# Transposes of attention weights and LayerNorm rows by DMA instead of by TensorE

### Which function is being tuned?

```python
h = _layernorm(x) * (1.0 + scale1) + shift1
mix = _token_mixer(h, ...)      # h @ w_in; group A: attention, group B: gated recurrence; @ w_o
x = _layernorm(ALPHA * x + gate1 * mix, ln1_g, ln1_b)
h = _layernorm(x) * (1.0 + scale2) + shift2
x = _layernorm(ALPHA * x + gate2 * _swiglu(h, w_ffn_in, w_ffn_out), ln2_g, ln2_b)
# group A, per chunk of 64 frames, 16 heads of 64:
s = jnp.einsum('bhtd,bhjd->bhtj', qc, kb) * scale + bias
p = jax.nn.softmax(jnp.where(valid, s, -jnp.inf), axis=-1)
o = jnp.einsum('bhtj,bjhd->bthd', p, vb)
```

### What does the change do?

The transposes of `hrow` (tiles 8 to 15), of the exponentials `Pb` and of `h2row` are taken out of the TensorE program with their ScalarE copies out of PSUM. The sync engine issues DMA transposes for them, from SBUF to SBUF, in one fixed order among its loads and stores. The product with V for a tile moves to the step of the next tile, the transposes of its output one more step on and to another PSUM bank. Evacuations of K, Q and V for groups 1 to 3, and of J, move from VectorE to ScalarE. The diff, cut:

```diff
 def on_dve(name):
-    if name[0] in ("K", "Q", "J"):
+    if name[0] == "J" or (name[0] in ("K", "Q", "V") and name[1] > 0):
+        return False
+    if name[0] in ("K", "Q"):
         return name[-1] == 1
...
+        def h_turn(T):
+            s.wait_ge(v_ln.h, v_ln.at("b", T))
+            h_in.inc(s.dma_start_transpose(out=hT[T // 4][:, :, (T % 4) * 128:(T % 4 + 1) * 128], in_=hrow[:]), T, by=16)
...
+        def p_turn(ga, T, pair):
+            s.wait_ge(a_exp.h, a_exp.at(ga, T, 2 * pair + 1))
+            if T > 8 or ga > 0:
+                s.wait_ge(pe_o.h, pe_o.at("a", *((ga, T - 1) if T > 8 else (ga - 1, 15)), pair))
+            pt_in[pair].inc(s.dma_start_transpose(out=PTb[pair][:].rearrange("p h (j q) -> p (h j) q", q=128), in_=Pb[pair][:].rearrange("p h u -> p (h u)")),
+                            ga, T, by=16)
...
+        for ga in range(4):
+            for T in range(8, 16):
+                p_turn(ga, T, 0)
+                p_turn(ga, T, 1)
+            if ga < 2:
+                s.wait_ge(v_add.h, v_add.at(ga, 15, 1))
+                btab_load(ga + 2)
...
+        def h2_turn(T):
+            s.wait_ge(v_h2.h, v_h2.at("d", T))
+            h2_in[T % 2].inc(s.dma_start_transpose(out=h2T[:, :, T * 128:(T + 1) * 128], in_=h2row[T % 2][:]), T, by=16)
+
+        x1_store(0)
+        x1_store(1)
+        x1_store(2)
+        h2_turn(0)
+        h2_turn(1)
+        x1_store(3)
+        h2_turn(2)
+        h2_turn(3)
...
@@ p_v: the product with V
-            pe.wait_ge(a_pt.h, a_pt.at(ga, T, pair))
+            pe.wait_ge(pt_in[pair].h, pt_in[pair].at(ga, T))
...
@@ TensorE, one step of attention
                 piece(0)
                 if was is not None:
-                    p_v(*was, 1)
+                    p_v(*was, 0)
                 piece(1)
                 scores(ga, T, 1)
-                p_tr(ga, T, 0)
+                if was is not None and before_a(*was) is not None:
+                    o_tr(*before_a(*was))
                 piece(2)
-                p_v(ga, T, 0)
+                if was is not None:
+                    p_v(*was, 1)
                 piece(3)
                 if s < 7 or ga < 3:
                     scores(*((ga, T + 1) if s < 7 else (ga + 1, 8)), 0)
-                p_tr(ga, T, 1)
-                if was is not None:
-                    o_tr(*was)
...
@@ p_exp: ScalarE's exponential
             if was is not None:
-                a.wait_ge(pe_pt.h, pe_pt.at(*was, h // 2))
+                a.wait_ge(pt_in[h // 2].h, pt_in[h // 2].at(*was))
...
@@ TensorE, start of the feed-forward
-        pe.wait_ge(a_h2.h, a_h2.at(3, 1))
+        for T in range(4):
+            pe.wait_ge(h2_in[T % 2].h, h2_in[T % 2].at(T))
```

More of the change, by code:

```diff
@@ L314, in emit_program @@
     psb = [p.bitcast(BF16) for p in ps]
-    psP = H3[:].bitcast(BF16)[:, 0:2048].rearrange("p (b c) -> p b c", b=2)[:, :, 0:640]
     def sig(name):
@@ L347, in emit_program @@
     row_in = [sig("row_in%d" % i) for i in range(2)]
+    h_in = sig("h_in")
+    h2_in = [sig("h2_in%d" % i) for i in range(2)]
+    pt_in = [sig("pt_in%d" % i) for i in range(2)]
     o_out = [sig("o_out%d" % i) for i in range(2)]
@@ L354, in emit_program @@
     pe_s = sig("pe_s")
-    pe_pt = sig("pe_pt")
     pe_o = sig("pe_o")
@@ L368, in emit_program @@
     a_exp = sig("a_exp")
-    a_pt = sig("a_pt")
     a_oT = sig("a_oT")
@@ L374, in emit_program @@
     a_ss = sig("a_ss")
-    a_h2 = sig("a_h2")
     a_sg = sig("a_sg")
@@ L628, in sp_prog, with btab_load @@
         x_load(11)
[L629 to L639, removed]
+        def h_turn(T):
+            s.wait_ge(v_ln.h, v_ln.at("b", T))
+            h_in.inc(s.dma_start_transpose(out=hT[T // 4][:, :, (T % 4) * 128:(T % 4 + 1) * 128], in_=hrow[:]), T, by=16)
+        for T in range(8, 14):
+            h_turn(T)
+            if T in (8, 9):
+                x_load(T + 4)
+            elif T in (12, 13):
+                x_load(T + 2)
+        def btab_load(ga):
             for h in range(4):
                 btab_in[ga % 2][h].inc(s.dma_start(out=btab[ga % 2][:, h, :], in_=biasd[ga * 4 + h]), ga, by=16)
+        def p_turn(ga, T, pair):
[4 more added lines that the diff above has]
+                            ga, T, by=16)
+        s.wait_ge(pe_ds.h, pe_ds.at("h", 3, 1))
+        btab_load(0)
+        h_turn(14)
+        h_turn(15)
+        btab_load(1)
+        for ga in range(4):
[5 more added lines that the diff above has]
+                btab_load(ga + 2)
         s.wait_ge(a_mod.h, a_mod.at("T2"))
@@ L666, in sp_prog, with x1_store @@
         SH2_in.inc(s.dma_start(out=SH2bc[:], in_=mod_row(3)), "row", by=16)
-        for T in range(8):
+        def x1_store(T):
             s.wait_ge(v_x1.h, v_x1.at("b", T))
             x1_out[T].inc(s.dma_start(out=zscr[T * 128:(T + 1) * 128, :], in_=x1[T]), "x1", by=16)
+        def h2_turn(T):
[9 more added lines that the diff above has]
+        h2_turn(3)
+        x1_store(4)
+        x1_store(5)
+        h2_turn(4)
+        x1_store(6)
+        h2_turn(5)
+        x1_store(7)
+        h2_turn(6)
+        h2_turn(7)
         s.wait_ge(a_mod.h, a_mod.at("T3"))
@@ L727, in need_h @@
                 else:
-                    once(a_h, "x", T, 1)
+                    once(h_in, T)
         def unit(kind, *arg, lo=0, hi=16):
@@ L822, in pe_prog @@
                     x_chunk(0, c, *range(4))
[L824 to L835, removed]
         def k_tr(gr, tg):
@@ L890, in pe_prog @@
             unit("I", gr, 5)
-            if gr > 0:
-                ln_tr(6 + 2 * gr)
             unit("I", gr, 6)
             unit("I", gr, 7)
-            if gr > 0:
-                ln_tr(7 + 2 * gr)
         unit("K", 0, 1, 0)
@@ L909, in pe_prog @@
             unit("V", 0, T)
-        ln_tr(14)
         unit("Q", 0, 0, 0)
-        ln_tr(15)
         unit("Q", 0, 0, 1)
@@ L948, in scores @@
             pe_s.inc(mm, ga, T, pair)
-        def p_tr(ga, T, pair):
-            was = (ga, T) if pair == 1 else before_a(ga, T)
-            if was is not None:
[L953 to L960, removed]
         def p_v(ga, T, pair):
@@ L973, in p_v @@
                     pe.wait_ge(a_mod.h, a_mod.at("T1"))
-            elif before_a(ga, T) is not None:
-                pe.wait_ge(a_oT.h, a_oT.at("a", *before_a(ga, T)))
-            pe.wait_ge(a_pt.h, a_pt.at(ga, T, pair))
+            pe.wait_ge(pt_in[pair].h, pt_in[pair].at(ga, T))
             for hd in range(2):
@@ L984, in o_tr @@
             pe.wait_ge(v_on.h, v_on.at("onb", ga, T))
+            if before_a(ga, T) is not None:
+                pe.wait_ge(a_oT.h, a_oT.at("a", *before_a(ga, T)))
             for a2 in range(2):
-                mm = pe.transpose(psb[7][:, 512 + a2 * 128:512 + (a2 + 1) * 128], onb[T % 2][:, a2 * 128:(a2 + 1) * 128], ident_b[:])
+                mm = pe.transpose(psb[5][:, a2 * 128:(a2 + 1) * 128], onb[T % 2][:, a2 * 128:(a2 + 1) * 128], ident_b[:])
             pe_tr.inc(mm, "onb", ga, T)
@@ L1041, in ds_o @@
             pe.wait_ge(v_tok.h, v_tok.at("r", n, p))
-            pe.wait_ge(a_ev.h, a_ev.at("J", 8 + T8, 0))
-            pe.wait_ge(v_ev.h, v_ev.at("J", 8 + T8, 1))
+            pe.wait_ge(a_ev.h, a_ev.at("J", 8 + T8, 1))
             if not last_of_group(n, p):
@@ L1079, in pe_prog @@
             if n == 0:
-                p_v(3, 15, 1)
+                p_v(3, 15, 0)
+                o_tr(3, 14)
             if n >= 2:
@@ L1083, in pe_prog @@
             unit("F", gr, tg, 1)
+            if n == 0:
+                p_v(3, 15, 1)
             unit("QB", gr, tg, 0)
+            unit("QB", gr, tg, 1)
             if n == 0:
                 o_tr(3, 15)
-            unit("QB", gr, tg, 1)
             if n == 1:
@@ L1196, in pe_prog @@
         wo(3, 3)
[L1199 to L1207, removed]
         for nb in (1, 2):
@@ L1213, in pe_prog @@
         wo(3, 5)
-        h2_tr(0)
         wo(3, 6)
         wo(3, 7)
-        h2_tr(1)
         wo(0, 4)
@@ L1220, in pe_prog @@
         wo(0, 6)
-        h2_tr(2)
         wo(0, 7)
-        h2_tr(3)
-        pe.wait_ge(a_h2.h, a_h2.at(3, 1))
-        after = {2: 4, 3: 5, 4: 6, 5: 7}
+        for T in range(4):
+            pe.wait_ge(h2_in[T % 2].h, h2_in[T % 2].at(T))
         for n_, (j, th_) in enumerate(F1):
@@ L1237, in pe_prog @@
             if n_ == 6:
-                pe.wait_ge(a_h2.h, a_h2.at(7, 1))
+                for T in range(4, 8):
+                    pe.wait_ge(h2_in[T % 2].h, h2_in[T % 2].at(T))
             for part in range(2):
@@ L1242, in pe_prog @@
                 pe_unit.inc(mm, "f1", j, th_, "gu"[part])
-            if n_ in after:
-                h2_tr(after[n_])
             if ada_quarter(j, th_) is not None:
@@ L1346, in x_chunk @@
             a_h.inc(act(hT[tg][:, c, :], ps[chunk_bank(tg, c)], AF.Identity, scale=modfm[:, 16 + c:17 + c], bias=modfm[:, c:c + 1]), "xc", tg, c)
-        def h_half(T, hf):
-            a.wait_ge(pe_tr.h, pe_tr.at("hrow", T, hf))
```

(47 more changed lines are left out.)

### What does the profiler show before the change?

How to read it: one execution, slowest core, us unless ns; L and a number is a source line. 1 busy time by engine, 2 the same in 40 slices (tenths; PEclk the granted TensorE clock), 3 DMA queues, 4 the chain that set the end, 5 groups by cost and what they waited for, 6 DMA issues and landing times.

```text
span 1977.9 us, 32784 instructions; the slowest of 8 cores (1970.5 to 1977.9 us)
## 1 busy us (share of the span) xinstructions
PE 1808.6 (91%) x12284; PEld 987.0 (50%) x12284; DVE 846.3 (43%) x1419; ACT 602.1 (30%) x1225; POOL 177.3 (9%) x330
## 2 busy tenths in 40 slices
PE   0167999999999999998989999999999999999997
PEld 0154666575766566554444444444444444444443
DVE  2025664688888836665787000100100000023068
ACT  2025461566667646663346000000000000000000
POOL 2101010101010020100010100110000001000000
PEclk9978999999999999999999999999999999999999
DMA  9999643476846296649793695764554456775676
GB/s 194 167 207 214 129 95 75 71 124 105 154 75 99 44 155 102 98 77 213 235 180 117 107 149 86 123 105 71 107 85 65 68 82 111 160 155 116 120 196 208
DMA packets 67418, 249.38 MB, mean 126 GB/s; under 512 B 8032, under 2 KB 8512, under 8 KB 61888
## 3 DMA queue, kind: packets, MB, share of 16 engines
q0 software_dynamic: 46080, 167.79, 53.6%
q1 hardware_dynamic: 21184, 79.50, 12.5%
HBM read 391.91 MB, written 23.12 MB: 210 GB/s over the span
## 4 chain that ended last, share of the span: by engine, by line
PE 74%; DMA 12%; DVE 6%; issue 3%; ACT 3%; another core or an unknown queue 1%; SPq 1%; POOL 0%; DVEq 0%; ACTq 0%; POOLq 0%
PE pp_S L1241 15%; PE pp_ps L1241 15%; PE pp_ps L792 9%; PE pp_ps L788 8%; PE pp_S L1256 4%; PE pp_H L1256 4%; DMA sb_slot<-w_ada 4%; PE pp_ps L1256 3%; PE pp_S L788 2%; PE pp_S L792 2%; PE pp_H L959 2%; PE pp_S L947 2%; DMA sb_xb<-xs 2%; DMA sb_x1p<-xs 2%; DMA sb_half<-w_in 1%
## 5 line engine op out<-in xcount | busy, mean ns | idle before, releaser
L1241 PE MATMUL pp_S<-sb_h2T,sb_half 128*128 128x512 bf16 x1408 | 312.8, 380 | 6.6 <-ACT sb_h2T L1300 6.6
L1241 PE MATMUL pp_ps<-sb_h2T,sb_half 128*128 128x512 bf16 x1408 | 311.0, 379 | 0.0
L788 PE MATMUL pp_ps<-sb_hT,sb_half 128*128 128x512 bf16 x1104 | 254.8, 383 | 2.1 <-DVE sb_hT L1763 2.1
L1241 PEld LDWEIGHTS pp_S<-sb_h2T,sb_half 128*128 128x128 bf16 x1408 | 137.4, 98 | 171.8 <-issue 9.5
L1241 PEld LDWEIGHTS pp_ps<-sb_h2T,sb_half 128*128 128x128 bf16 x1408 | 136.9, 98 | 163.9
L788 PEld LDWEIGHTS pp_ps<-sb_hT,sb_half 128*128 128x128 bf16 x1104 | 104.9, 99 | 117.2 <-issue 6.8
L792 PE MATMUL pp_ps<-sb_half,sb_hT 128*128 128x256 bf16 x1344 | 160.2, 273 | 0.0
L2165 DVE TENSOR_TENSOR sb_actT<-sb_sgb,pp_S 128x512 bf16<-128x512 f32 x44 | 30.2, 687 | 261.4 <-PE pp_S L1241 261.4
L2165 DVE TENSOR_TENSOR sb_actT<-sb_sgb,pp_ps 128x512 bf16<-128x512 f32 x44 | 30.2, 687 | 260.9 <-PE pp_ps L1241 260.9
L792 PEld LDWEIGHTS pp_ps<-sb_half,sb_hT 128*128 128x128 bf16 x1344 | 128.6, 98 | 14.9
L1256 PE MATMUL pp_H<-sb_ringE,sb_actT 128*128 128x512 bf16 x528 | 129.5, 379 | 0.0
(11 more groups left out here) (212 smaller groups left out, 2352.8 us busy)
## 6 DMA issues: line engine op xcount, KB each, us to landing
sb_half<-w_f POOLq DMA_DIRECT2D x88, 512.0 KB, 12.7
sb_slot<-w_ada POOLq DMA_DIRECT2D x64, 512.0 KB, 16.4
sb_half<-w_in POOLq DMA_DIRECT2D x64, 512.0 KB, 16.1
sb_ringE<-w_f POOLq DMA_DIRECT2D x44, 512.0 KB, 10.1
sb_xb<-xs SPq DMA_DIRECT2D x16, 1024.0 KB, 18.7
sb_slot<-w_o POOLq DMA_DIRECT2D x20, 512.0 KB, 20.6
sb_adaR<-w_adam POOLq DMA_DIRECT2D x16, 512.0 KB, 10.2
sb_x1p<-xs SPq DMA_DIRECT2D x8, 1024.0 KB, 13.7
```

Of the source, the lines that this page charges most:

```text
L788: mm = pe.matmul(bank, w[:, kc, c0:c0 + 128], hT[tg][:, kc, :], start=kc == 0, stop=kc == 15)
L1241: mm = pe.matmul(ps[b_ + part], slot8[2 * i + part][:, kc, c0:c0 + 128], h2T[:, kc, th_ * 512:(th_ + 1) * 512], start=kc == 0, stop=kc == 15)
```

### What were the times without the change?

| what | before |
|---|---|
| time, median of 3 (lowest to highest) | 1978.65 us (1978.17 to 1979.08) |
| span of the profiled execution | 1977.9 us |
| TensorE, VectorE, ScalarE busy | 91%, 43%, 30% |
| first and last transpose of attention weights start | 361.0 and 693.0 us |
| TensorE transposes of `h2row` | x128, 9.2 us busy |
| ScalarE copies to `h2T` | x16, 15.5 us busy |
| weight queue's share of the 16 DMA engines, 400 to 720 us | 60.3% |
| 1 MB loads of x rows, issue to landing | 18.7 us |

### Faster or slower?

New time over old: 1.0815, so slower.

The kernel became slower: 2139.22 us (median of 4, 2135.86 to 2143.21) against 1978.41 us beside it, ratio 1.0815 with a 95% interval of 1.080 to 1.0831. The forecast was 1944 us. (Disturbed runs, in which one die is slower, are left out of all times and ratios here.)

A forecast was written before the change was run, and what follows sets the result against it. TensorE was taken to bound attention, with a second chain close behind. Savings of 32 (attention), 5 (first LayerNorm) and 3 (second) make 40, less about 5 for later weights: 1978.65 - 35 = 1944 us, range 1922 to 2020.

The forecast's parts named there:

- TensorE bounds attention and loses 47 us of transposes there: Attention: TensorE is busy 99.13 of 100 us; twenty transposes fewer a step save 1.5 us, 47 us for the stage.
- VectorE and ScalarE's chain stands behind it and leaves 32 us: Attention: single score buffer makes a chain of 8.7 to 9 us a step; 9.5 us expected, saving 32 us in all.
- A turn lands in an estimated 4 to 6 us, of which 7 would hide: Attention: each 320 KB transfer takes 4 to 6 us; up to about 7 us hides in a step of 9 us.
- path to the slow side: Attention: small pieces share engines with weights, a turn needs 10 us, a step 12, kernel near 2025 us; slower 0.31.
- The first LayerNorm gives 5 us: Before the first LayerNorm's projections: 128 transposes that kept TensorE about 9 us go, giving 5 us.
- The second LayerNorm gives 3 us net: Before the feed-forward: saved transposes, minus 8 us, against a longer wait behind 1 MB stores, plus 5 us.
- 5 us for weights that land later: Weight loads: later landing costs about 5 us, taken off the summed saving of 40 us.

### Why was the prediction wrong?

**The main cause.** In attention each DMA transpose, called a turn here, moves the 320 KB of one pair of heads in pieces of 256 bytes, 80 for each of the 16 DMA engines. While weight loads are in flight, an engine does one such piece for each weight packet (477 and 477 from 530 to 540 us, 0.335 us for one of each). The turns that held the stage up landed in 11 to 26 us instead of 3.4. Buffers for the exponentials and their transposes are single, so ScalarE and then TensorE stop: TensorE waited 124.8 us for the transposed attention weights, and attention went from 331.3 to 444.9 us. Three runs show it. With copies of the same bytes in rows of 2560 bytes attention took 350.3 us, with copies in pieces of 256 bytes 433.1 us, nothing transposed in either. With the transposes kept and the weight loads cut to an eighth it took 319.3 us. The attention part alone made the kernel 1.0593 times as long.

**TensorE bounds attention and loses 47 us of transposes there: right about the bound, too high as a saving.** It had 99.13 of 100 us before. Even with the weight loads cut to an eighth, its busy time fell only from 328.3 to 297.6 us, 31 us. The 47 us was the sum of the transposes' own busy time. Of the difference, part is the clock after short waits (granted 0.98 for the stage instead of 1.00); the rest was not separated.

**VectorE and ScalarE's chain stands behind it and leaves 32 us: mis-sized.** Nearly undisturbed, with the weight loads cut to an eighth, the stage gained 12 us. A step took 10.1 us (319.3 us over 31.5 steps) against 9.5 forecast and 10.5 before. TensorE's idle time was 22 us where it had been 3. The chain as it was summed has no term for the conditioning pieces that eight of the 32 steps carry, two runs of 0.78 to 0.94 us each, which write to the same PSUM tile as the scores; that they make up the difference was not tried.

**A turn lands in an estimated 4 to 6 us, of which 7 would hide: this is the step that failed.** The median was 4.4 us, so the estimate came true and did not help. A stage in which every turn must land within a step of about 9 us pays for each late one: the largest was 25.8 us, and 11 of 64 made ScalarE wait 129.6 us in all. The profile before had the warning: weights held the DMA engines for 60.3% of the time in bursts of 512 KB loads that took 12 to 18 us, and a turn in such a burst cannot count on the gaps. The prediction treated bursts as an average. Its path to the slow side named the right mechanism, small pieces sharing the engines with weights, but gave every turn 10 us, which made 2025 us, above the range's own end at 2020; the measured loss, 113.6 us in attention, is over twice the 48 us that it gave. The 10 us came from plain loads of the same size, and these are few pieces: eight loads were at most 1152 packets for 2.62 MB, 9 for each engine and load, where a turn has 80.

The Trainium skill, "DMA: Bandwidth & Descriptors", section "Queues, rings and completion order", says that each DMA engine goes round-robin between the queues it has work for, a packet at a time. The trace agrees: from 530 to 540 us the engines moved 477 small pieces and 477 weight packets. The Trainium skill, "Advanced Engine Details and Errata", section "X-Bar Transpose (TRN2)", says that transposing DMAs are as fast as regular ones. Against a plain copy in rows of 2560 bytes the trace does not agree: 3.3 against 2.4 us at their fastest, and 25.8 against 11.2 us at their slowest, beside weight loads; the measurement decides. Against plain copies in pieces of 256 bytes it comes near: attention took 444.9 us with turns and 433.1 us with these.

**The first LayerNorm gives 5 us: right in sign, and the near number is partly luck.** The time to the first scores fell from 356.3 to 346.7 us, 9.6 us. But with only the attention part of the change, and these rows transposed by TensorE as before, it was 350.1 us already, so about 3 us are left for the rows; why the rest came was not tried. Transposes and weights meet there too, but nothing has to have a row transposed within a step of 9 us, and TensorE waited 3.6 us for one.

**The second LayerNorm gives 3 us net: wrong in sign.** The wait before the feed-forward was forecast to grow by 5 us. TensorE now waited 69.1 us for transposed rows, and the stretch grew by 60.6 us. The first two turns fall into the loads of the first feed-forward weights and took 50.9 us at the longest. Such a turn has 128 pieces for each engine, an estimated 43 us at 0.335 us each. With this part alone in the kernel before, the whole was about 23 us slower, ratio 1.0119; with copies in pieces of 1024 bytes in place of its transposes, 5 us. A further 31 us on the slowest core, 20 on the mean of the eight, appear only in the whole change, with a store of x1 that took 31.8 us instead of 4.5; their cause stays open.

**5 us for weights that land later: not what happened.** No wait of TensorE for weights grew in attention; the loss was on the small transfers, not on the large ones.

### What carries over to other kernels?

Before putting a short DMA into a loop that must turn around in a few microseconds, look at which bursts share the engines with it, and price it by the burst, not by the median landing. Bytes are the wrong unit there: count pieces for each engine, and think of more buffers for the result, as many as the longest burst has steps (not tried here). TensorE work that looks avoidable can be the cheap choice, since its time is short and the same in every step.

### What did the runs show of the hardware?

- A transposing DMA from SBUF to SBUF shows in the trace as pieces of 256 bytes: 128 x 1280 bf16 landed in 3.3 us at best, 128 x 2048 bf16 in 4.3 us. The sync queue spent 1.35 us on issuing one, against 0.46 us for a row copy, and up to 14.1 us for an attention turn when the engines were full (29.5 us for a turn of the second LayerNorm).
- Beside weight packets of 3.6 KB and 0.32 us, a DMA engine moved one piece of 256 bytes for each of them: 477 and 477 from 530 to 540 us. A transfer can also get next to nothing through for 4 us after its issue, one packet from 518 to 522 us beside 175 of weights.
- A matmul of 256 columns that took 0.12 us (1.91 us for sixteen) at a granted clock of 1.00, 2.4 GHz, took 0.21 us (3.41 us for sixteen) at 0.50, 1.2 GHz, right after TensorE had stood idle for about 20 us.
